# A router on unscaled rows, an output projection in two halves, and groups chosen by sorting

## The chip, the cores and the metric

The kernel runs on one core of a Trainium2 chip. The time is that of the device, in microseconds (us), lower is better. Engines are called PE (TensorE), DVE (VectorE), ACT (ScalarE), POOL (GpSimd) and SP (SyncE, which here only issues DMAs).

## What is computed

One step of a layer for 256 prompt tokens and 8 sample tokens of width 1024. Two mixers (RWKV-7 time mixing and a convolution module) give `merged`, which is projected and added to the input; a mixture of experts follows. The part around the change, in the reference:

```python
y = merged.astype(xn.dtype) @ p['w_out']                    # mixers
h = x + mix
y = h + _moe(_rmsnorm(h, p['norm2_g']), p)

# _moe, xf = the normed rows
scores = jax.nn.sigmoid(xf @ p['w_router'])                 # 64 experts
biased = scores + p['e_bias']
grp = biased.reshape(n, 8, 8)
grp_score = jnp.sum(lax.top_k(grp, 2)[0], axis=-1)          # 8 groups
_, gidx = lax.top_k(grp_score, 4)                           # 4 groups stay
_, eidx = lax.top_k(jnp.where(emask, biased, -jnp.inf), 8)  # 8 experts of them
wsel = take(scores, eidx); gate = wsel / sum(wsel) * 2.5
routed = sum over the 8 experts of gate * (silu(x @ w_gate) * (x @ w_up)) @ w_down
shared = (silu(xf @ ws_gate) * (xf @ ws_up)) @ ws_down
```

with `_rmsnorm(x, g) = x * rsqrt(mean(x*x) + 1e-6) * g`. All arrays are float32; an expert has three matrices of 1 MB.

## The kernel before

The program is written with one instruction stream for each engine and semaphores between them (`wait_ge`, `note`, `link`; `link` also waits for its own instruction to end). There is no scheduler: the order in each stream is the order written. The matmul helper is line 1310, the activation helper line 1611, so most PE and ACT work shows under these two lines.

Tokens lie in three tiles: t = 0 and 1 with 128 prompt tokens each, t = 2 with the 8 samples; they are handled in the order `TAIL = (0, 2, 1)`. Behind the mixers comes this chain.

- `w_out`: for k = 0 to 5 PE waits for `merged_ready` of k and does `prompt_out(k, t)` for both tiles (two matmuls of 512 columns each), then k = 6 and 7 of tile 0 (signal `wo_mm` 1), the samples (`wo_mm` 2), then k = 6 and 7 of tile 1 (`wo_mm` 3). DVE makes `merged` (L1835 to L1845).
- DVE adds the input rows (`residual`, L826 and L831, signal `h2_ready`, 2 for a prompt tile and 4 for the samples); ACT takes the mean square and its root; DVE forms the reciprocal and the normed row times `norm2_g` (`normed`, L838, signal `x2_ready`), with columns rearranged so that the transposes read contiguous pieces.
- PE transposes the normed rows (`turn_tokens`, L489), ACT copies them to `x2T` (`x2t_ready`), and PE multiplies them with `wr`, the router weights (`route`). ACT takes the sigmoid (`sc`), DVE chooses four groups and eight experts (L853 to L879, signal `mk_ready`).
- In the meantime PE does the shared expert's gate and up products, `shared_gate_up(j, part)` for two halves j and two parts, from slot 3 of the weights. After `mk_ready` it computes each token's position in its expert's list; DVE writes one-hot lists (L894), PE turns them into row numbers (`index`), DVE rounds them (L907), POOL gathers the rows from `xg` (L1108).
- The expert loop runs over 32 pairs of experts. For each, PE transposes the gathered rows (L571), does gate and up, transposes the hidden rows (L602) and does the down product. The hidden rows are read there at every second float.

Weights lie in five slots of 3 MB. SP issues `load_item(part, slot)` (L392), part 0 gate, 1 up, 2 down, for slots 0 to 2 and slot 3's down after the mixers; slot 3 first holds the shared expert and gets its own gate and up weights when all four shared products are done (`shg_mm` 4). Slot 4 lies over `CS`, the input rows and the router's `wr` and `ebias`, and is loaded after `mk_ready`. In the loop SP waits for `h_mm` of a pair (its gate and up slots are free), issues the next ones, then waits for `yx_mm` (its down slots are free) and issues these.

Of the kernel before, what the change touches and what calls it, by code (L numbers as in the profile page):

```python
# [22 lines left out]
ALU = mybir.AluOpType  # L23
# [3 lines left out]
D = 1024  # L27
# [84 lines left out]
def layer_step(nc, A, out, stop=9):  # L112

    ctx = ExitStack()
    with ctx:
# [110 lines left out]
        ebias = top.take(NE)  # L226
        assert F.at <= TOTAL - 6144
# [194 lines left out]
        def moe_sp(sp):  # L422
# [5 lines left out]
            load_item(sp, 2, 3, expert_w(2, 3))  # L428
            sp.wait_ge(S['x2_ready'], 3)
# [3 lines left out]
            sp.dma_start(xg[NP:NT, :], x2p[0:NS, 2, :]).then_inc(S['x2_out'], 16)  # L433
            sp.wait_ge(S['mk_ready'], 1)
            for part in range(3):
                load_item(sp, part, 4, expert_w(part, 4))
# [3 lines left out]
            sp.dma_start(wsd, A['ws_down'][0].rearrange("(j p) d -> p j d", p=128)).then_inc(S['wsd_in'], 16)  # L440
# [43 lines left out]
        def moe_pe(pe, note, mm):  # L484
            def turn_tokens(t):
                r = tile_rows(t)
                pe.wait_ge(S['x2_ready'], TAIL.index(t) + 1)
# [14 lines left out]
            turn_tokens(0)  # L502
            turn_tokens(2)
            pe.wait_ge(S['wr_in'], 32)
            route(0)
            turn_tokens(1)
            route(2)
            note(route(1), 'rt_mm')

# [25 lines left out]
            pe.wait_ge(S[f'wgu_in{SHARED_SLOT}'], 32)  # L535
            shared_gate_up(0, 0)
            shared_gate_up(0, 1)
# [9 lines left out]
            shared_gate_up(1, 0, 0, KT // 2)  # L547
# [72 lines left out]
            shared_gate_up(1, 0, KT // 2, KT)  # L620
            index(1)
            shared_gate_up(1, 1, 0, KT // 2)
# [3 lines left out]
            shared_gate_up(1, 1, KT // 2, KT)  # L626
# [90 lines left out]
        def moe_act(act, note, link, fn):  # L717
            for n, t in enumerate(TAIL):
                r = tile_rows(t)
                act.wait_ge(S['h2_ready'], (2, 6, 8)[n])  # L720
                link(fn(flat(CS)[0:r, 0:D], xrow[0:r, t, :], ACT.Square, accum_out=stat[0:r, 9 + t:10 + t]), 'act_chain')
                note(fn(stat[0:r, 12 + t:13 + t], stat[0:r, 9 + t:10 + t], ACT.Sqrt, scale=1.0 / D,
                        bias=K['rms_eps'][0:r, :]), 'h2std_ready')
            for n, t in enumerate(TAIL):
                r = tile_rows(t)
                for h in range(2):
                    act.wait_ge(S['x2t_mm'], 2 * n + h + 1)
                    note(fn(x2T[:, 4 * h:4 * h + 4, 128 * t:128 * t + r],
                            B[2 * t + h][:, :].rearrange("p (k c) -> p k c", k=4)[:, :, 0:r], ACT.Copy), 'x2t_ready')
            act.wait_ge(S['rt_mm'], 1)  # L730
            act.wait_ge(S['sc_ready'], 1)
            for t in range(3):
# [1421 lines left out]
```

## Time and profile before

| | |
|---|---|
| median of 3 runs | 1085.85 us (1083.43 to 1086.27) |
| profiled execution | 1085.97 us |
| its span, first to last instruction | 1084.2 us |
| mean granted clock of TensorE | 0.943 of 2.4 GHz |
| busy: PE, DVE, POOL, ACT | 953.9, 534.3, 361.9, 230.3 us |
| moved by DMA | 295.67 MB |

The span runs from the first to the last instruction of the profiled execution; its time holds 1.8 us more. An engine's busy time is a sum over stages with different limits. A granted clock of 1.00 is 2.4 GHz, 0.50 is 1.2 GHz.

### The profile page before, as it was taken

To read this page: it belongs to the slowest core of one execution; us is meant where nothing else is said; L and a number is where in the kernel's file an instruction comes from. 1 tells how busy PE (TensorE), PEld (TensorE's weight loads), DVE (VectorE), ACT (ScalarE), POOL (GpSimd) and SP (SyncE) were. 2 spreads that over 40 slices of the span, in tenths; PEclk is the share of its full clock that TensorE was granted. 3 is DMA by queue.
4 is the path that set the end of the run, shared out by engine and by line. 5 is a ranking of instruction groups with operands and counts; after the bars stand their busy time and mean duration, and the time that the engine had idled before them with its cause. 6 is when DMAs were issued, how large, how long until landed. Compare 5 with 4: busy or idle time off the path is not lost. (4 is left out here: it accounts for less than half of the span.)

```text
span 1084.2 us, 17780 instructions
## 1 busy us (share of the span) xinstructions
PE 953.9 (88%) x7237; PEld 568.7 (52%) x7237; DVE 534.3 (49%) x1035; ACT 230.3 (21%) x476; POOL 361.9 (33%) x393
## 2 busy tenths in 40 slices
PE   5999999999999987788989889988887879879896
PEld 4878777877887775357434333333333333323231
DVE  2158848866895869835133121111113353425585
ACT  3241134116113411530111011211111111111012
POOL 0049808933990795001111110101103232412230
PEclk9999999999999999889999898898988989889899
DMA  8545254434525183394999999999999999999821
GB/s 233 172 134 182 83 166 136 147 102 145 189 97 151 51 305 115 138 386 149 378 415 421 420 414 418 407 412 409 404 417 407 414 392 397 403 420 401 345 89 42
DMA packets 90780, 295.67 MB, mean 273 GB/s; under 512 B 19602, under 2 KB 50900, under 8 KB 65847
## 3 DMA queue, kind: packets, MB, share of 16 engines
q1 hardware_dynamic: 72503, 254.02, 61.3%
q0 software_dynamic: 18192, 40.46, 9.9%
q8 instruction: 60, 0.98, 0.4%
q14 instruction: 25, 0.20, 0.1%
HBM read 284.12 MB, written 36.30 MB: 296 GB/s over the span
## 5 line engine op out<-in xcount | busy, mean ns | idle before, releaser
L1310 PE MATMUL bank<-big 64*64 64x64 f32 (+5 forms) x6794 | 895.5, 363 | 105.8 <-DMA big<-in_w_up 60.4
L1310 PEld LDWEIGHTS bank<-big 64*64 64x64 f32 (+2 forms) x6794 | 517.3, 151 | 434.2 <-issue 344.3
L1611 ACT ACTIVATE big<-bank 128x512 f32<-128x512 f32 (+7 forms) x283 | 121.4, 450 | 688.1 <-PE bank L1310 387.4
L1108 POOL DMA_INDIRECT big<-xg,big x32 | 33.3, 1041 | 457.1 <-PE bank L571 373.6
L2105 POOL TENSOR_SCALAR big<-big 128x256 f32<-128x256 f32 x120 | 132.4, 1104 | 1.7
L935 DVE TENSOR_TENSOR big<-big,bank 128x256 f32<-128x256 f32 x32 | 13.5, 421 | 232.2 <-ACT big L1611 232.2
L2117 POOL TENSOR_TENSOR big<-big 128x256 f32<-128x256 f32 x120 | 94.4, 787 | 0.3
L1901 DVE SCALAR_TENSOR_TENSOR big<-big 128x256 f32<-128x256 f32 x120 | 79.2, 660 | 4.1
L1001 DVE SCALAR_TENSOR_TENSOR big<-big 128x1024 f32<-128x1024 f32 (+1 forms) x48 | 61.5, 1280 | 25.5 <-DMA big<-yrows,big 22.7
L1123 POOL DMA_INDIRECT big<-yrows,big x48 | 52.0, 1084 | 54.0 <-DVE big L1001 29.7
L1611 ACT ACTIVATE big<-big 128x272 f32<-128x272 f32 (+8 forms) x104 | 48.2, 508 | 47.4 <-DVE big L826 11.9
L944 DVE COPY big<-bank 128x512 f32<-128x512 f32 x32 | 22.1, 692 | 63.6 <-PE bank L1310 63.6
L2101 POOL TENSOR_SCALAR big<-big 128x256 f32<-128x256 f32 x4 | 2.2, 550 | 147.8 <-DVE big L1879 147.8
L1611 ACT ACTIVATE big<-bank,big 128x272 f32<-128x272 f32 x50 | 23.1, 486 | 111.7 <-PE bank L1310 111.7
L571 PEld LDWEIGHTS bank<-big 128*128 128x128 f32 x256 | 27.6, 142 | 27.4 <-issue 27.4
L1611 ACT ACT_TABLE_LOAD x30 | 38.5, 1283 | 1.3 <-PEq L2146 0.7
L571 PE MATMUL bank<-big 128*128 128x128 f32 x256 | 35.2, 281 | 2.2 <-DMA big<-xg,big 2.2
L1818 DVE SCALAR_TENSOR_TENSOR big<-bank,big 128x272 f32<-128x272 f32 x26 | 12.9, 496 | 45.5 <-ACT big L1611 45.5
L988 DVE TENSOR_TENSOR big<-big,bank 128x512 f32<-128x512 f32 (+1 forms) x36 | 24.6, 684 | 18.8 <-PE bank L1310 15.7
L1150 POOL DMA_INDIRECT yrows<-big x26 | 27.4, 1055 | 7.9 <-issue 7.9
L602 PEld LDWEIGHTS bank<-big 128*128 128x128 f32 x64 | 10.2, 206 | 26.9 <-issue 26.9
L1954 DVE TENSOR_TENSOR big<-bank,big 128x512 f32<-128x512 f32 x20 | 13.8, 692 | 14.1 <-PE bank L1310 14.1
(163 smaller groups left out, 408.0 us busy)
## 6 DMA issues: line engine op xcount, KB each, us to landing
big<-in_w_gate SPq DMA_DIRECT2D x64, 1024.0 KB, 16.3
big<-in_w_up SPq DMA_DIRECT2D x64, 1024.0 KB, 22.5
big<-in_w_down SPq DMA_DIRECT2D x64, 1024.0 KB, 14.3
big<-in_w_in SPq DMA_DIRECT2D x29, 1024.0 KB, 5.4
yrows<-big POOLq DMA_DIRECT2D x32, 512.0 KB, 3.4
big<-in_w_out SPq DMA_DIRECT2D x2, 2048.0 KB, 16.6
big<-in_state_wkv SPq DMA_DIRECT2D x32, 64.0 KB, 2.3
out_wkv_s<-big SPq DMA_DIRECT2D x32, 64.0 KB, 4.0
```

The costliest lines, as they stand in the source:

```text
L571: ins = nc.tensor.transpose(ps_x[h][:, 128 * (k % 4):128 * (k % 4) + 128], xe[q % NXE][:, 128 * k:128 * k + 128], ident)
L944: note(v.tensor_copy(ye[q % NYE][:, 512:1024], ps_y[1][:, :]), 'ye_dve')
L988: note(v.tensor_tensor(x, x, comb_bank(q, n)[0:r, :], AD), 'cb_sum')
L1001: note(v.scalar_tensor_tensor(out=xrow[0:r, t, :], in0=early[k % NEB][0:r, :], scalar=gate8e[0:r, t, j:j + 1], in1=xrow[0:r, t, :], op0=M, ...
L1108: pool.indirect_dma_start(out=x[0:n, :], out_offset=None, in_=xg, in_offset=bass.IndirectOffsetOnAxis(ap=idxu[0:n, col:col + 1], axis=0), ...
L1123: pool.indirect_dma_start(out=early[k % NEB][0:r, :], out_offset=None, in_=yrows[0:PASS, :], in_offset=bass.IndirectOffsetOnAxis(ap=rows[0 ...
L1150: pool.indirect_dma_start(out=yrows[0:PASS, :], out_offset=bass.IndirectOffsetOnAxis(ap=rowsu[:, c:c + 1], axis=0), in_=ye[q % NYE], in_of ...
L1310: return nc.tensor.matmul(out_, lhsT=lhsT, rhs=rhs, start=start, stop=stop)
L1611: return nc.scalar.activation(out_, in_, f, **kw)
L1901: note(v.scalar_tensor_tensor(out=acc, in0=u, scalar=cw, in1=acc, op0=M, op1=AD), 'tap')
L2105: note(gp.tensor_scalar(TP[:, w % 3, :], u, cw, None, ALU.mult), 'tapm')
L2117: note(gp.tensor_tensor(acc, acc, TP[:, w % 3, :], ALU.add), 'tapm')
```

## The change

- The router's transposes take the residual rows themselves, before the norm (`turn_raw`, every eighth column: `xrow[0:r, t, k:D:KT]`), as soon as they are there. The gain `norm2_g` is multiplied into `wr` once (`gcol`, a new small DMA), and the token's factor is the `scale` of the sigmoid. The normed rows are still made, and are transposed and copied a second time for the shared expert, behind the router.
- `w_out`: twelve steps in a written order, in which tile 0 gets all eight k and tile 1 four, then the samples, then tile 1's other four. DVE does tile 0's norm ahead of the samples' residual. ACT writes its squares to `x2p` and no longer to `CS`.
- The four groups are chosen by a sort (`max`) of the eight group scores, a fill of the lower four of the sorted with a low number, and `match_replace`, in place of all pairwise comparisons; one addition masks the experts.
- Of the shared products fewer come before the positions and more between the indices.
- SP loads parts 0 and 1 of expert 4 and `wsd` earlier, each when its place is free.

```diff
@@ -426,18 +427,20 @@
                 for part in range(3):
                     load_item(sp, part, e, expert_w(part, e))
             load_item(sp, 2, 3, expert_w(2, 3))
+            sp.wait_ge(S['h2_ready'], 8)
+            load_item(sp, 0, 4, expert_w(0, 4))
             sp.wait_ge(S['x2_ready'], 3)
             sp.dma_start(grow, A['normf_g'].rearrange("(a d) -> a d", a=1).partition_broadcast(128)) \
               .then_inc(S['grow_in'], 16)
             sp.dma_start(xg[0:NP, :].rearrange("(t p) d -> p t d", p=128), x2p[:, 0:2, :]).then_inc(S['x2_out'], 16)
             sp.dma_start(xg[NP:NT, :], x2p[0:NS, 2, :]).then_inc(S['x2_out'], 16)
+            load_item(sp, 1, 4, expert_w(1, 4))
+            sp.dma_start(wsd, A['ws_down'][0].rearrange("(j p) d -> p j d", p=128)).then_inc(S['wsd_in'], 16)
             sp.wait_ge(S['mk_ready'], 1)
-            for part in range(3):
-                load_item(sp, part, 4, expert_w(part, 4))
+            load_item(sp, 2, 4, expert_w(2, 4))
             sp.wait_ge(S['shg_mm'], 4)
             load_item(sp, 0, 3, expert_w(0, 3))
             load_item(sp, 1, 3, expert_w(1, 3))
-            sp.dma_start(wsd, A['ws_down'][0].rearrange("(j p) d -> p j d", p=128)).then_inc(S['wsd_in'], 16)
             for q in range(NPAIR):
                 after = [e for e in (2 * q, 2 * q + 1) if e + NSLOT < NE]
                 if after:
@@ -482,9 +485,18 @@
         def moe_pe(pe, note, mm):
+            def turn_raw(t):
+                r = tile_rows(t)
+                pe.wait_ge(S['h2_ready'], (2, 8, 6)[t])
+                for k in range(KT):
+                    ins = nc.tensor.transpose(B[2 * t + k // 4][:, 128 * (k % 4):128 * (k % 4) + r],
+                                              xrow[0:r, t, k:D:KT], ident[0:r, 0:r])
+                    if k % 4 == 3:
+                        note(ins, 'x2t_mm')
+
             def turn_tokens(t):
-                pe.wait_ge(S['x2_ready'], TAIL.index(t) + 1)
+                pe.wait_ge(S['x2_ready'], 1 + (0, 2, 1)[t])
@@ -499,13 +511,13 @@
                              k == 0, k == KT - 1)
                 return ins
 
-            turn_tokens(0)
-            turn_tokens(2)
-            pe.wait_ge(S['wr_in'], 32)
+            for t in TAIL:
+                turn_raw(t)
             route(0)
-            turn_tokens(1)
             route(2)
             note(route(1), 'rt_mm')
+            for t in TAIL:
+                turn_tokens(t)
 
             sw = slot_w[SHARED_SLOT]
 
@@ -533,8 +545,9 @@
                 note(ins, 'shd_mm')
 
             pe.wait_ge(S[f'wgu_in{SHARED_SLOT}'], 32)
+            pe.wait_ge(S['x2t_ready'], 12)
             shared_gate_up(0, 0)
-            shared_gate_up(0, 1)
+            shared_gate_up(0, 1, 0, 2)
             pe.wait_ge(S['mk_ready'], 1)
 
             for t in range(3):
@@ -544,7 +557,7 @@
             for s in range(3):
                 ins = mm(ps_pos[:, 192:256], K['ones'], MK[:, s, :], s == 0, s == 2)
             note(ins, 'pos_mm')
-            shared_gate_up(1, 0, 0, KT // 2)
+            shared_gate_up(0, 1, 2, 4)
             pe.wait_ge(S['rout_ready'], 1)
             pe.wait_ge(S['sc_ready2'], 3)
 
@@ -617,13 +630,13 @@
                 note(ins, 'yx_mm')
 
             index(0)
-            shared_gate_up(1, 0, KT // 2, KT)
+            shared_gate_up(0, 1, 4, KT)
             index(1)
-            shared_gate_up(1, 1, 0, KT // 2)
+            shared_gate_up(1, 0)
             index(2)
             pe.wait_ge(S['cnt_ready'], 1)
             turn(0)
-            shared_gate_up(1, 1, KT // 2, KT)
+            shared_gate_up(1, 1)
 
             def turn_gates(q):
 
@@ -715,23 +728,35 @@
 
 
         def moe_act(act, note, link, fn):
-            for n, t in enumerate(TAIL):
+            def squares(t):
                 r = tile_rows(t)
-                act.wait_ge(S['h2_ready'], (2, 6, 8)[n])
-                link(fn(flat(CS)[0:r, 0:D], xrow[0:r, t, :], ACT.Square, accum_out=stat[0:r, 9 + t:10 + t]), 'act_chain')
+                act.wait_ge(S['h2_ready'], (2, 8, 6)[t])
+                link(fn(x2p[0:r, t, :], xrow[0:r, t, :], ACT.Square, accum_out=stat[0:r, 9 + t:10 + t]), 'act_chain')
                 note(fn(stat[0:r, 12 + t:13 + t], stat[0:r, 9 + t:10 + t], ACT.Sqrt, scale=1.0 / D,
                         bias=K['rms_eps'][0:r, :]), 'h2std_ready')
-            for n, t in enumerate(TAIL):
+
+            def turned_tokens(n, t):
                 r = tile_rows(t)
                 for h in range(2):
                     act.wait_ge(S['x2t_mm'], 2 * n + h + 1)
                     note(fn(x2T[:, 4 * h:4 * h + 4, 128 * t:128 * t + r],
                             B[2 * t + h][:, :].rearrange("p (k c) -> p k c", k=4)[:, :, 0:r], ACT.Copy), 'x2t_ready')
+
+            squares(0)
+            squares(2)
+            turned_tokens(0, 0)
+            squares(1)
+            turned_tokens(1, 2)
+            turned_tokens(2, 1)
             act.wait_ge(S['rt_mm'], 1)
             act.wait_ge(S['sc_ready'], 1)
+            act.wait_ge(S['x2_ready'], 3)
             for t in range(3):
                 r = tile_rows(t)
-                note(fn(sc[0:r, t, :], ps_rt[0:r, 64 * t:64 * t + 64], ACT.Sigmoid), 'sc_ready2')
+                note(fn(sc[0:r, t, :], ps_rt[0:r, 64 * t:64 * t + 64], ACT.Sigmoid, scale=stat[0:r, 6 + t:7 + t]),
+                     'sc_ready2')
+            for n, t in enumerate(TAIL):
+                turned_tokens(3 + n, t)
             for j in range(2):
                 act.wait_ge(S['shg_mm'], 2 * j + 1)
                 note(fn(sgs[:, j, :], ps_sh[j][:, 0:NT], ACT.Sigmoid), 'shs_ready')
@@ -833,22 +858,23 @@
 
             def normed(t):
                 r = tile_rows(t)
-                dve.wait_ge(S['h2std_ready'], TAIL.index(t) + 1)
+                dve.wait_ge(S['h2std_ready'], (1, 3, 2)[t])
                 link(v.reciprocal(stat[0:r, 6 + t:7 + t], stat[0:r, 12 + t:13 + t]), chain)
                 link(v.scalar_tensor_tensor(
                     out=x2p[0:r, t, :].rearrange("q (k p) -> q p k", k=KT),
                     in0=xrow[0:r, t, :].rearrange("q (p k) -> q p k", k=KT), scalar=stat[0:r, 6 + t:7 + t],
                     in1=grow[0:r, :].rearrange("q (p k) -> q p k", k=KT), op0=M, op1=M), 'x2_ready')
 
+            dve.wait_ge(S['wr_in'], 48)
+            link(v.tensor_tensor(wr, wr, gcol.unsqueeze(2).broadcast_to([128, KT, NE]), M), chain)
             residual(0)
+            normed(0)
             residual(2)
-            normed(0)
             residual(1)
             normed(2)
             normed(1)
             note(v.memset(sc, 0.0), 'sc_ready')
 
-            dve.wait_ge(S['wr_in'], 32)
             dve.wait_ge(S['sc_ready2'], 3)
             link(v.tensor_tensor(bi, sc, ebias.unsqueeze(1).broadcast_to([128, 3, NE]), AD), chain)
             for t in range(3):
@@ -856,21 +882,17 @@
                     ins = v.max(out=m8[:, 8 * t + q, :], in_=bi[:, t, 8 * q:8 * q + 8])
             link(ins, chain)
             link(v.tensor_tensor(gs.rearrange("p t g -> p (t g)"), m8[:, :, 0], m8[:, :, 1], AD), chain)
-            other = gs.unsqueeze(2).broadcast_to([128, 3, 8, 8])
-            own = gs.unsqueeze(3).broadcast_to([128, 3, 8, 8])
-
-            link(v.tensor_tensor(G2, other, own, ALU.is_equal), chain)
-            link(v.tensor_tensor(G2.rearrange("p t a b -> p t (a b)"), G2.rearrange("p t a b -> p t (a b)"),
-                                 K['lower_group'].unsqueeze(1).broadcast_to([128, 3, 64]), M), chain)
-            link(v.tensor_tensor(G1, other, own, ALU.is_gt), chain)
-            link(v.tensor_tensor(G1, G1, G2, AD), chain)
-            link(v.tensor_reduce(gm, G1, AX.X, AD), chain)
-            link(v.tensor_scalar(gm, gm, 3.5, None, ALU.is_lt), chain)
-            link(v.tensor_scalar(gpen, gm, 1e30, -1e30, M, AD), chain)
+            for t in range(3):
+                ins = v.max(out=m8b[:, t, :], in_=gs[:, t, :])
+            link(ins, chain)
+            link(v.memset(m8b[:, :, 4:8], -3e38), chain)
+            for t in range(3):
+                ins = v.match_replace(out=gm[:, t, :], in_to_replace=m8b[:, t, :], in_values=gs[:, t, :],
+                                      imm_value=-3e38)
+            link(ins, chain)
+            link(v.tensor_scalar(gpen, gm, -2e38, -1e30, ALU.is_ge, M), chain)
             by_group = lambda x: x.rearrange("p t (g c) -> p t g c", g=8)
-            wide = lambda x: x.unsqueeze(3).broadcast_to([128, 3, 8, 8])
-            link(v.tensor_tensor(by_group(bm), by_group(bi), wide(gm), M), chain)
-            link(v.tensor_tensor(by_group(bm), by_group(bm), wide(gpen), AD), chain)
+            link(v.tensor_tensor(by_group(bm), by_group(bi), gpen.unsqueeze(3).broadcast_to([128, 3, 8, 8]), AD), chain)
             for t in range(3):
                 link(v.max(out=m8b[:, t, :], in_=bm[:, t, :]), chain)
                 link(v.match_replace(out=rp[:, t, :], in_to_replace=m8b[:, t, :], in_values=bm[:, t, :],
@@ -1290,6 +1312,7 @@
             sp.dma_start(grow, A['norm2_g'][0:1, :].partition_broadcast(128)).then_inc(S['grow_in'], 16)
             sp.dma_start(wr, A['w_router'][0].rearrange("(p k) e -> p k e", k=KT)).then_inc(S['wr_in'], 16)
             sp.dma_start(ebias, A['e_bias'][0:1, :].partition_broadcast(128)).then_inc(S['wr_in'], 16)
+            sp.dma_start(gcol, A['norm2_g'][0].rearrange("(p k) -> p k", k=KT)).then_inc(S['wr_in'], 16)
             after_sample_step(NG - 1)
             after_group(NG - 1)
 
@@ -1584,20 +1607,16 @@
                              k == 0, k == KT - 1)
                 return ins
 
-            for k in range(KT - 2):
+            for t, k in ((0, 0), (1, 0), (0, 1), (0, 2), (1, 1), (1, 2), (0, 3), (0, 4), (1, 3), (0, 5), (0, 6), (0, 7)):
                 pe.wait_ge(S['merged_ready'], k + 1)
-                for t in range(2):
-                    prompt_out(k, t)
-            for k in range(KT - 2, KT):
-                pe.wait_ge(S['merged_ready'], k + 1)
-                ins = prompt_out(k, 0)
+                ins = prompt_out(k, t)
             note(ins, 'wo_mm')
             for k in range(KT):
                 for i in range(4):
                     ins = mm(B[4][32 * i:32 * i + NS, 0:QD], MA[:, k, NP + 1:NCOL:2], w_out_sb[:, k, QD * i:QD * i + QD],
                              k == 0, k == KT - 1)
             note(ins, 'wo_mm')
-            for k in range(KT - 2, KT):
+            for k in range(4, KT):
                 ins = prompt_out(k, 1)
             note(ins, 'wo_mm')
             moe_pe(pe, note, mm)
```

Two waits of DVE and POOL for `x2t_mm` go from 6 to 12, and `gcol` gets its place behind `ebias`.

## Rows read from the trace of the kernel before

**Rows 1.** Stretches of the span; columns: us, busy time by engine, clock, DMA share, GB/s.

```profile
474.66:513.30 38.64, 32.29 (x182) 28.52 (x183) 20.32 (x80) 7.71 (x17) 3.13 (x3) 0.87 0.58 216
513.30:533.97 20.67, 20.54 (x104) 8.36 (x103) 3.92 (x13) 2.24 (x5) 0.99 (x1) 1.00 0.95 374
533.97:1010.00 476.03, 413.99 (x1860) 169.47 (x1862) 137.14 (x296) 69.22 (x143) 93.31 (x88) 0.91 1.01 409
```

**Rows 2.** Two stretches of 3 us, same columns.

```profile
531.00:534.00 3.00, 3.00 (x15) 0.86 (x12) 0.83 (x3) 0.03 (x1) 0.00 (x0) 1.00 0.91 377
534.00:537.00 3.00, 2.91 (x20) 1.98 (x21) 2.42 (x9) 1.64 (x3) 0.99 (x1) 1.00 0.71 218
```

**Rows 3.** Timeline of SP's queue: start, us, line, transfer, count.

```profile
496.65 0.34 SPq L392 DMA_DIRECT2D big<-in_w_gate  x1
...
514.22 0.44 SPq L440 DMA_DIRECT2D big<-in_ws_down  x1
521.05 0.33 SPq L392 DMA_DIRECT2D big<-in_w_gate  x1
...
533.97 0.80 SPq L392 DMA_DIRECT2D big<-in_w_down  x2
```

**Rows 4.** Stretches of PE's chain, columns as in rows 1.

```profile
475.13:478.54 3.41, 1.10 (x9) 0.86 (x9) 3.34 (x5) 2.07 (x5) 0.00 (x0) 1.00 1.02 423
...
479.37:482.84 3.47, 3.47 (x18) 3.47 (x17) 1.54 (x2) 0.20 (x1) 0.00 (x0) 0.50 1.02 331
...
484.68:488.11 3.43, 3.43 (x34) 3.32 (x34) 0.00 (x0) 1.88 (x2) 0.00 (x0) 0.87 0.73 299
488.11:495.28 7.17, 7.17 (x32) 5.74 (x31) 6.13 (x41) 0.81 (x4) 0.00 (x0) 1.00 0.00 2
496.68:499.00 2.32, 2.32 (x19) 2.30 (x20) 1.82 (x7) 0.00 (x0) 0.00 (x0) 1.00 0.50 120
500.70:501.50 0.80, 0.80 (x8) 0.77 (x7) 0.05 (x2) 0.00 (x0) 0.00 (x0) 1.00 0.95 399
508.81:513.30 4.49, 4.49 (x18) 3.81 (x19) 0.00 (x0) 1.20 (x2) 0.99 (x1) 0.62 0.09 18
```

**Rows 5.** Timeline of all engines: start, us, engine, line, count, idle time before.

```profile
460.18 0.44 DVE L1845 TENSOR_TENSOR big<-big 128x272 f32<-128x272 f32 x1
...
466.00 0.19 PEld L1310 LDWEIGHTS bank<-big 128*128 128x128 f32 x1 [0.24 <-issue]
...
475.11 1.29 DVE L826 TENSOR_TENSOR big<-bank,big 128x512 f32<-128x512 f32 x2
...
475.13 1.10 PE L489 MATMUL bank<-big 128*128 128x128 f32 x8 [0.47 <-DVE big L838]
...
478.71 1.98 DVE L838 SCALAR_TENSOR_TENSOR big<-big 128x1024 f32<-128x1024 f32 x1
...
484.79 0.60 ACT L1611 ACTIVATE big<-bank 128x512 f32<-128x512 f32 x1 [0.25 <-PE bank L489]
...
488.63 0.36 DVE L853 TENSOR_TENSOR big<-big 128x192 f32<-128x192 f32 x1 [7.61 <-ACT big L1611]
...
491.03 0.36 DVE L862 TENSOR_TENSOR big<-big 128x192 f32<-128x192 f32 x1
...
494.21 0.23 DVE L875 MAX8 big<-big 128x8 f32<-128x64 f32 x1
...
496.68 9.97 PE L1310 MATMUL bank<-big 128*128 128x64 f32 x60 [1.40 <-DVE big L879]
...
501.50 0.16 DVE L907 TENSOR_SCALAR big<-bank 128x1 uint32<-128x1 f32 x1 [0.75 <-PE bank L1310]
```

**Rows 6.** The page's costliest groups: busy us, mean ns, idle time before.

```profile
L571 PEld LDWEIGHTS bank<-big 128*128 128x128 f32 x256 | 27.6, 142 | 27.4 <-issue 27.4
...
L571 PE MATMUL bank<-big 128*128 128x128 f32 x256 | 35.2, 281 | 2.2 <-DMA big<-xg,big 2.2
...
L602 PEld LDWEIGHTS bank<-big 128*128 128x128 f32 x64 | 10.2, 206 | 26.9 <-issue 26.9
```

More of the change, by code:

```diff
@@ L226, in layer_step @@
         ebias = top.take(NE)
+        gcol = top.take(KT)
         assert F.at <= TOTAL - 6144
@@ L1049, in rows_and_gates @@
                 dve.wait_ge(S['x2_out'], 32)
-                dve.wait_ge(S['x2t_mm'], 6)
+                dve.wait_ge(S['x2t_mm'], 12)
                 v.memset(early[2], 0.0)
@@ L1115, in moe_pool @@
             pool.wait_ge(S['yrows_in'], 16 * (NPAIR + 1))
-            pool.wait_ge(S['x2t_mm'], 6)
+            pool.wait_ge(S['x2t_mm'], 12)
             def early_rows(k):
```

## Prediction

> **What bounds the kernel now.** First the stretches of the span. From 533.97 us to 1010 us the DMA share is 1.01 at 409 GB/s while PE is busy for 413.99 of 476.03 us [rows 1]: the expert loop waits for weights, and what it still has to fetch is fixed. So the end moves only if the stream of weights starts to run without a hole earlier. In the stretch before, 513.30 to 533.97, the share is 0.95, and its hole lies at the end: 0.91 and then 0.71 in 531 to 537 [rows 2]. SP's own rows say why: at 521.05 it sends the gate and up weights that pair 0 has freed, and then nothing until the down weights at 533.97, right after which pair 1's gate and up weights follow [rows 3]. The queue is empty by then, so that issue starts the unbroken stream, and PE gives its signal (`yx_mm` of pair 0). From 513.30 to 533.97 PE is busy for 20.54 of 20.67 us [rows 1]. So what counts is when PE starts pair 0, now at 513.30; each microsecond gained before that should be one at the end, and nothing else here reaches it.
>
> Then PE from the end of `w_out` (474.66) to 513.30. It is busy for 32.29 of 38.64 us at a mean clock of 0.87 [rows 1]. Its pieces: router of tile 0, 3.47 us at a clock of 0.50; routers of tiles 2 and 1, 3.43 us at 0.87; two shared products, 7.17 us; positions, 2.32 us; one index, 0.80 us; first gather's transposes and half a shared product, 4.49 us at 0.62 [rows 4]. Between them PE waits for the norms (DVE's 1.98 us each), for `mk_ready` (1.40 us before 496.68) and for the gather [rows 5].
>
> **The change, part by part.**
>
> *Order of `w_out`.* A step (one k of one tile) is four records 0.43 us apart (0.19 of weight load and 0.24 between [rows 5]), 1.72 us. The 16 steps stay 16. Tile 0 ends two of them, 3.4 us, sooner; tile 1 still ends at 474.66. The last merge ends at 460.62 [rows 5]; step (0,7), the twelfth, comes at about 462.2, so it doesn't wait. Worth on the path: nothing in itself, but tile 0's residual, square and norm, and the samples', now end under tile 1's last four steps. DVE now waits for tile 0's root ahead of the samples' residual; by estimate 1.29 (residual), 3 (square and root), 1.98 (norm) and 1.8 (samples), 8 of the 10.3 us that tile 1 and the samples still take. If a merge were late, each microsecond would go to the end of `w_out`.
>
> *Scaling `wr` by `gcol`.* One DVE pass over 512 columns, 0.7 us as two such additions take 1.29 [rows 5], in DVE's idle time after 460.62; and one 4 KB DMA sent before a wait of SP that lasts until 424. Nothing, with 3 us of cover.
>
> *Raw transposes.* They need only the residuals: tile 0's can start at 474.7, tile 1's when DVE has added its two halves (1.29 us, so 476.0). What they read is new: every eighth float of a row, 32 bytes apart. No row shows that. Contiguous, eight take 1.10 us [rows 5], the last one 0.28 of it as L571's do [rows 6], so 0.12 a step. The nearest row with a step is L602, whose source steps by two floats: its weight load takes 206 ns where L571's contiguous one takes 142 [rows 6]. Lower bound 0.12 (no cost); upper bound, the 0.064 us growing in proportion to the distance (seven times as far): 0.12 + 0.45 = 0.57. I take L602's own, 0.18: 24 x 0.18 = 4.4 us, so PE is through at 479.1, and ACT's copies and tile 1's square fit beneath.
>
> The SBUF page of the Trainium skill ("SBUF — State Buffer", in Door 1: The DMA port swizzle) says that reads are fast inside a 16-byte line and that each access that crosses to a new line pays, so four floats is as far as one strides for free. The trace agrees that even two floats apart costs 64 ns; by lines touched, 32 bytes apart would pay that three times.
>
> *Routers on raw rows.* Before: 3.47 + 3.43 = 6.90 us, more than half of it at the low clock (1.2 GHz). The clock fell after 475.13 to 478.54, where PE did 1.10 us of transposes and waited, and came back to 2.4 GHz inside 484.68 to 488.11 (0.87) [rows 4]. All at full clock: 2.32 us for 18 such steps is 0.129 each, 2.1 a tile, 1.4 for the samples, 5.5 in all; all low: 3.47 x 2 + 1.7 = 8.6. I take 7.3, nearest to before's: the route follows transposes again. `rt_mm` at 486.4, against 488.1.
>
> *Normed transposes, now behind the router.* 24 x 0.12 = 2.9 us, and the last copy 0.6 (ACT's 0.60 [rows 5]): shared products start at 489.85. This is new on the path; before they started with `rt_mm`. Then one product, 7.17 / 2 = 3.59, and a quarter of one, 0.90: PE comes to the positions at 494.34. (ACT's sigmoids now wait for `x2_ready` as well, and these copies stand behind them; the norms end at about 481, 5 us before `rt_mm`.)
>
> *Choice of groups.* Out: 491.03 to 494.21, nine operations, 3.2 us. In: three sorts, a fill, three replacements, a comparison and one 192-wide addition: at most 0.23 us for each small one (a sort of 64) and 0.36 for the wide one [rows 5], 2.2 one after the other, some 1.8 with the overlap of three in a row. DVE started at 488.63, 0.5 after `rt_mm`, and PE's wait on its L879 ended at 496.68 [rows 5], 8.0 later. Now it starts at 486.9 and needs 6.6: 493.5. That is 0.8 before PE comes. So of 1.4 us saved only 0.55 count; the rest is under the shared product.
>
> *From positions to pair 0.* 2.32 to 496.66; DVE adds (0.36) and writes a one-hot (0.52), 497.6, under a quarter product; index, 498.4; half a product 1.79 and an index, 501.0; a whole product and an index, 505.4. The first gather's transposes start 7.3 us after their index now (501.50 to 508.81 [rows 4, 5]): 505.75, so PE waits 0.35. Transposes 1.0, last product 3.59: 510.35. Now 513.30: **2.95 us earlier**. The 4.49 us at 0.62 become 2.8 for the same work, as PE has no 2 us hole before them; I count that in.
>
> *DMAs.* Two parts of expert 4 and `wsd`, 3 MB, move from 496.65 and 514.22 [rows 3] into a stretch in which the share is 0.00 [rows 4]. SP now waits for `h2_ready` and `x2_ready` ahead of them; behind these waits stand only the `normf` row and the copies to `xg`, which wait for the same norm, and start behind 1 MB more (2.5 us), done at about 490, before the first gather. Taking `wsd` out of 513 to 534 only widens the hole at 533, as PE gives the signal: nothing. Should the queue not run dry there, up to 2.5 us more.
>
> **Sum.** Profiled 1085.97 (span 1084.2 and 1.8 around it), 0.1 above the median of the three runs: 1085.97 - 2.95 = 1083.0 us.
>
> **Rivals.**
> 1. *Strided reads cost nothing and the clock holds.* Transposes 2.9, routers 5.5: `rt_mm` at 483.05, 3.35 us better than above: 6.3 in all, 1079.7. For it: where PE's next load is prefetched a longer load is hidden. Against: the clock fell here before. In part (either one) it gives 1081 to 1082.
> 2. *A weight load pays for every separate piece of a row that it touches,* so that 32 bytes apart cost three times L602's excess, 0.31 a step: 7.4 us instead of 4.4. The gain shrinks to nothing: 1086.0. This is where the skill's SBUF page would put it.
> 3. *They cost in proportion to the distance,* 0.57 a step: 13.7 us. PE is through at 488.4 and everything comes 9.3 later than in my sum, 6.3 behind now: 1092. It decides from 0.30 a step (no gain) and is slower by 0.3% from 0.44.
> 4. *The clock falls again during the second set of transposes* and the shared product after it runs at 0.50, as at 508.81 to 513.30, where that cost 1.7 us [rows 4]: 1084.7. The page "TensorE: Matmul & The Clock Gate" (Part 4: PE-mode transpose) of the Trainium skill says that transposes don't count as work for the clock; the trace shows a fall only after transposes together with a wait.
> 5. *The gain doesn't reach the end:* the stream has slack elsewhere: 1085.9.
>
> **Chances.** Mine 0.35, first rival 0.31, second 0.15, third 0.08, fourth 0.07, fifth 0.04. What a measurement can tell is about 0.3%, 3.3 us. Faster by more: the first rival and the upper quarter of mine, 0.40. Slower by more: the third and some accident, 0.10. Between: 0.50. Mine alone runs from 1081.5 to 1084.5; the range takes in the first rival and the second, 1079.7 to 1087.2, and leaves the third out.
>
> **What would show it.** Right: raw transposes at 0.18 us each from 474.7; `rt_mm` near 486.4; positions starting when PE comes, near 494.3, with `mk_ready` before it; pair 0 near 510.4; a hole of the DMA queue that still ends with the down weights, near 531. Wrong: a transpose above 0.3 us, a clock of 0.50 after 488, `merged_ready` waits inside `w_out`, or a DMA share under 1 after 536.

## The result and the profile after

The changed kernel takes 1079.85 us (median of 13 executions, 1076.66 to 1082.65), the kernel before, on the same chip, 1086.27 (13, 1083.27 to 1088.78): a ratio of 0.9938, 95% interval 0.9926 to 0.9950. Forecast were 1083.0, a gain of 2.95 us; measured are 6.4. The profiled execution takes 1079.23, its span 1077.4 (before 1085.97 and 1084.2).

PE's chain after, by stretches; columns as in [rows 1] (us, busy time of PE, its weight loads, DVE, ACT and POOL, clock, DMA share, GB/s):

```profile
474.64:477.58 2.94, 2.94 (x25) 2.80 (x24) 2.71 (x4) 2.27 (x5) 0.00 (x0) 1.00 1.02 424
477.58:482.24 4.66, 4.66 (x51) 4.48 (x49) 3.10 (x4) 2.58 (x6) 0.00 (x0) 1.00 1.01 422
482.24:484.90 2.66, 2.66 (x26) 2.23 (x25) 1.70 (x21) 2.21 (x8) 0.00 (x0) 1.00 0.96 385
484.90:485.73 0.83, 0.00 (x0) 0.03 (x1) 0.76 (x10) 0.69 (x2) 0.00 (x0) 1.00 1.02 395
485.73:490.28 4.55, 4.55 (x21) 3.87 (x22) 4.03 (x24) 0.39 (x1) 0.00 (x0) 1.00 1.02 422
...
506.16:526.75 20.59, 20.45 (x102) 8.26 (x103) 3.91 (x13) 2.24 (x5) 0.99 (x1) 1.00 0.83 323
526.75:1000.00 473.25, 405.67 (x1842) 167.41 (x1842) 135.50 (x295) 68.82 (x142) 92.76 (x87) 0.92 1.00 408
```

These are, in order, the raw transposes, the routers, the normed transposes, the wait for ACT's last copy, the shared products ahead of the positions, pair 0 and the stream. Pair 0 starts at 506.16, before at 513.30 [rows 1]. The clock is 1.00 in every stretch up to 526.75; in the same place before there were stretches at 0.50 and 0.62 [rows 4]. The last row is as before: the stream is full.

Some rows of the timeline after (start, us, engine, line, count, idle before), which answer to [rows 3] and [rows 5]:

```profile
460.21 0.69 DVE L869 TENSOR_TENSOR big<-big 128x512 f32<-128x512 f32 x1
464.25 1.29 DVE L851 TENSOR_TENSOR big<-bank,big 128x512 f32<-128x512 f32 x2 [3.35 <-PE bank L1333]
...
470.60 1.77 DVE L856 TENSOR_TENSOR big<-bank,big 8x256 f32<-8x256 f32 x4
...
485.56 0.31 DVE L886 MAX8 big<-big 128x8 f32<-128x8 f32 x3
...
487.18 0.23 DVE L897 MAX8 big<-big 128x8 f32<-128x64 f32 x1
...
489.62 0.33 SPq L393 DMA_DIRECT2D big<-in_w_down  x1
506.16 0.33 SPq L393 DMA_DIRECT2D big<-in_w_gate  x1
...
526.75 0.80 SPq L393 DMA_DIRECT2D big<-in_w_down  x2
...
971.50 0.52 SPq L393 DMA_DIRECT2D big<-in_w_gate  x1
```

`mk_ready` (the signal that the experts are chosen) comes at 489.62, 0.66 before PE asks for it; the group choice takes 485.56 to 487.18, 1.6 us instead of 3.2. Slot 3's load goes out 7.2 us earlier than before (506.16; 513.37 before), pair 0's down weights too (526.75; 533.97 in [rows 3]), and the span is 6.8 shorter.

### The profile page after: what moved, and what is told of

Read it like the earlier page. It is cut to its first block and busy times, and to the rows that moved or that the text cites. A ratio compares the mean times of both kernels' runs of the same rounds, so it can differ in the third digit from the quotient of the medians.

```text
span 1077.4 us, 17839 instructions
## 1 busy us (share of the span) xinstructions
PE 946.8 (88%) x7261; PEld 565.6 (52%) x7261; DVE 533.6 (50%) x1039; ACT 232.2 (22%) x482; POOL 363.4 (34%) x393
## 5 line engine op out<-in xcount | busy, mean ns | idle before, releaser
L1630 ACT ACTIVATE big<-bank,big 128x272 f32<-128x272 f32 (+2 forms) x53 | 23.8, 476 | 112.3 <-PE bank L1333 112.3
L615 PEld LDWEIGHTS bank<-big 128*128 128x128 f32 x64 | 10.2, 206 | 25.7 <-issue 25.7
```

Of the source, the lines that this page charges most:

```text
L1630: return nc.scalar.activation(out_, in_, f, **kw)
```

## The experiments

The theory to be tried is that PE's clock decides here: the changed kernel leaves PE without a long wait between `w_out` and pair 0, so everything there runs at 2.4 GHz, and strided transposes cost nothing. The rivals are that the gain is the work saved on DVE (groups), or the transfers sent earlier, or the order of `w_out`. The runs were on several chips, on which the kernel before took 1086.27 (after), 1087.62 (x1 to x4), 1087.33 (x5 to x8), 1088.99 (x9 to x11) and 1087.81 us (x12); so runs are compared by their ratios. For each the table gives the median (executions) and the ratio to the kernel before. From the profiled execution it gives the end of `w_out` on PE, SP's issue of slot 3's load (PE's progress, before the long stream), the time from the one to the other, and the span. The end of `w_out` alone differs by 2.1 us (473.4 to 475.5) between kernels that are alike up to there, so what a run does to PE's chain is read from the column "between".

| run | median us | ratio, 95% | end of `w_out` | slot 3's load | between | span |
|---|---|---|---|---|---|---|
| before | 1086.27 (13) | 1 | 474.7 | 513.4 | 38.7 | 1084.2 |
| after | 1079.85 (13) | 0.9938, 0.9926 to 0.9950 | 474.8 | 506.2 | 31.4 | 1077.4 |
| x1_router_normed | 1088.59 (10) | 1.0030, 1.0010 to 1.0051 | 473.6 | 512.9 | 39.3 | 1083.1 |
| x2_groups_before | 1083.56 (6) | 0.9958, 0.9937 to 0.9980 | 475.1 | 507.5 | 32.4 | 1081.5 |
| x3_sp_before | 1079.36 (5) | 0.9930, 0.9909 to 0.9950 | 475.4 | 506.8 | 31.4 | 1081.5 |
| x4_wout_before | 1086.06 (10) | 0.9990, 0.9963 to 1.0016 | 474.7 | 506.9 | 32.2 | 1080.6 |
| x5_before_filled | 1085.36 (10) | 0.9977, 0.9956 to 0.9998 | 473.6 | 508.8 | 35.1 | 1084.0 |
| x6_hole | 1096.91 (5) | 1.0091, 1.0059 to 1.0122 | 475.1 | 519.4 | 44.3 | 1095.0 |
| x7_hole_filled | 1085.42 (10) | 0.9989, 0.9970 to 1.0008 | 475.1 | 510.4 | 35.3 | 1084.3 |
| x8_no_second_set | 1087.05 (10) | 0.9997, 0.9983 to 1.0012 | 475.5 | 512.3 | 36.8 | 1085.4 |
| x9_no_second_filled | 1081.79 (5) | 0.9933, 0.9910 to 0.9956 | 475.4 | 506.3 | 30.9 | 1079.3 |
| x10_tail_filled | 1078.66 (4) | 0.9906, 0.9876 to 0.9935 | 474.4 | 505.8 | 31.4 | 1076.9 |
| x11_wout_before_filled | 1081.73 (6) | 0.9931, 0.9907 to 0.9955 | 474.0 | 506.4 | 32.5 | 1079.4 |
| x12_tail_filled_less | 1079.19 (6) | 0.9926, 0.9902 to 0.9950 | 473.4 | 504.7 | 31.4 | 1074.0 |

**One part undone at a time.** x1: the router works on the normed rows again, with one set of transposes and no scaling of `wr`; all else as changed.

```diff
             for t in TAIL:
-                turn_raw(t)
+                turn_tokens(t)
             route(0)
             route(2)
             note(route(1), 'rt_mm')
-            for t in TAIL:
-                turn_tokens(t)
```

> The changed kernel with its router back on normed rows: one set of transposes, no factor in the sigmoid, the rest as changed. Chain theory (what PE gains before pair 0 arrives at the end, one for one): PE waits for the norms of tiles 2 and 1, which end at 478.3 and 480.5, then has tile 1's transposes and the routers, 4.7 us at 2.4 GHz and up to 8 if the wait drops the clock to 1.2 GHz; the shared products then start at once. The positions start 3.4 to 6.1 us later than in the changed kernel, SP's load of slot 3 (506.16 there) comes at 509.5 to 512.3, and the span is 1081 to 1083.5. Transfer theory (the 3 MB of weights moved into the empty queue carry the gain): under 1 us lost, span 1077.4 to 1078.4.

Slot 3's load comes at 512.9, 0.6 beyond the late end of what was expected. From the end of `w_out` it takes 39.3 us, 8.0 more than in the changed kernel and 0.6 more than before, so the whole gain is gone though PE has 24 transposes less to do. Its stretches (columns as above):

```profile
474.00:478.00 4.00, 1.14 (x13) 0.81 (x11) 3.90 (x6) 2.82 (x7) 0.00 (x0) 0.97 1.00 414
478.00:482.00 4.00, 2.75 (x14) 2.75 (x14) 1.41 (x2) 1.33 (x3) 0.00 (x0) 0.50 1.02 426
482.00:486.00 4.00, 4.00 (x27) 3.88 (x27) 0.00 (x0) 1.16 (x1) 0.00 (x0) 0.50 1.00 386
```

PE is busy for 1.14 of 4 us while it waits for norms; then the clock is 0.50, and stays there past 494, though PE is busy without a break from 482.

x2 takes the old group choice back, and nothing else:

```diff
-            for t in range(3):
-                ins = v.max(out=m8b[:, t, :], in_=gs[:, t, :])
...
+            link(v.tensor_tensor(G2, other, own, ALU.is_equal), chain)
...
+            link(v.tensor_tensor(by_group(bm), by_group(bm), wide(gpen), AD), chain)
```

> The changed kernel with the choice of groups as before (pairwise comparisons). Chain theory: DVE reaches mk_ready about 1.4 us later, at 491.0; PE was there at 490.28, so 0.7 of it is seen: slot 3's load at 506.9, span 1078.1. If DVE's chain set the time all through: 1.4, 1078.8. If it is hidden altogether: 1077.4.

Between the end of `w_out` and slot 3's load it is 1.0 us more, where 0.7 was expected of this run and the prediction had 0.55; PE waits 0.78 us for `mk_ready`, and the clock stays at 1.00. By the ratios it is 0.0020, 2.2 us, above the changed kernel, with intervals that overlap.

x3 sends the transfers in the old order:

```diff
-            sp.wait_ge(S['h2_ready'], 8)
-            load_item(sp, 0, 4, expert_w(0, 4))
...
-            load_item(sp, 1, 4, expert_w(1, 4))
...
-            load_item(sp, 2, 4, expert_w(2, 4))
+            for part in range(3):
+                load_item(sp, part, 4, expert_w(part, 4))
```

(and `wsd` behind slot 3's load).

> The changed kernel with SP's order as before: expert 4 behind mk_ready, wsd behind slot 3. Chain theory: the loads are not what PE waits for, slot 3's load stays at 506.2 and the span within 0.8 us of 1077.4, the 0.8 if the first gather meets expert 4's 3 MB and PE waits for it. Transfer theory: at least 2.5 us lost (wsd's 1 MB at 420 GB/s inside the stream), span 1080 or more.

The ratio is 0.0008 below that of the changed kernel, and the time between is the same, 31.4 us: the earlier transfers are worth nothing that can be measured. The rival of the transfers falls. (The profiled execution is the slowest of the five; its span is long behind slot 3's load.)

x4 takes the old order of `w_out` back:

```diff
-            for t, k in ((0, 0), (1, 0), (0, 1), (0, 2), (1, 1), (1, 2), (0, 3), (0, 4), (1, 3), (0, 5), (0, 6), (0, 7)):
+            for k in range(KT - 2):
                 pe.wait_ge(S['merged_ready'], k + 1)
-                ins = prompt_out(k, t)
+                for t in range(2):
+                    prompt_out(k, t)
+            for k in range(KT - 2, KT):
+                pe.wait_ge(S['merged_ready'], k + 1)
+                ins = prompt_out(k, 0)
...
-            for k in range(4, KT):
+            for k in range(KT - 2, KT):
```

> The changed kernel with PE's order in w_out as before (tile 0 ends two steps later, DVE's order as changed). Chain theory: tile 0's residual, root and norm then hold up the samples' and tile 1's residuals, to about 475.6 and 477.0 in place of 472.4 and 476.1; the raw transposes end 0.4 us later; span 1077.8, and 1079 to 1081 if the short waits of PE between the transposes are enough to drop the clock. If the order of w_out carried the gain by itself: its 3.4 us, 1080.8.

In the profiled execution the time between is 0.8 longer, where 0.4 was expected, and the clock is 1.00 from 474 to slot 3's load. But the ten executions fall apart: five take 1081.07 to 1084.03 at a mean clock of 0.946 to 0.951, five take 1088.09 to 1091.83 at 0.940 to 0.944. PE's rows in the profiled one (start, us, engine, line, count, idle before):

```profile
474.52 1.05 PE L492 MATMUL bank<-big 128*128 128x128 f32 x8
475.75 1.04 PE L492 MATMUL bank<-big 8*128 8x8 f32 x8 [0.18 <-DVE big L856]
477.07 1.16 PE L492 MATMUL bank<-big 128*128 128x128 f32 x8 [0.28 <-DVE big L851]
```

Two short waits, 0.18 and 0.28 us, stand between the sets, which the new order closes. In this execution they did not lower the clock; whether they do so in the slower five is tried in x11.

**The clock by itself.** A filler is one unused matmul, two records of 0.43 us each, in a bank that is free there: `mm(ps[1][:, :], ident, const[:, 0:512])`. x5 is the kernel *before* with two fillers between tile 0's and the samples' transposes, and two ahead of the first gather's:

```diff
             turn_tokens(0)
+            filler(2)
             turn_tokens(2)
...
             pe.wait_ge(S['cnt_ready'], 1)
+            filler(2)
             turn(0)
```

> The kernel before, with two matmuls of 512 columns, whose result nobody reads, put into each of PE's two waits (behind tile 0's transposes, 476.2 to 478.5, and ahead of the first gather's transposes, 506.6 to 508.8). Clock theory (PE's waits drop the clock to 1.2 GHz, and that is over half of what the change gained): the clock stays at 1.00 from 475 to 515; routers and transposes save about 2.9 us, the gather's stretch 1.5; span about 1080. If the transposes lower the clock whatever stands between them, or the clock had no part: 1084.2.

Work that nobody needs brings slot 3's load 4.6 us forward, to 508.8; 1.0 of this is an earlier end of `w_out`, and 3.6 are gained behind it, half of what the change gained there; so at least this much can be had by the clock alone. The clock was expected to hold throughout, but it still falls once, behind PE's wait for `mk_ready`. Stretches of x5, and the wait:

```profile
490.00:494.00 4.00, 2.60 (x19) 2.08 (x18) 3.52 (x18) 0.00 (x0) 0.00 (x0) 1.00 0.10 16
494.00:498.00 4.00, 4.00 (x17) 3.22 (x16) 2.19 (x7) 0.00 (x0) 0.00 (x0) 0.62 0.95 391
...
492.52 7.69 PE L1316 MATMUL bank<-big 128*128 128x64 f32 x37 [1.40 <-DVE big L885]
```

The kernel before has the same wait, 1.40 us [rows 5], and its clock stayed at 1.00 behind it, so a wait of this length is not always followed by a fall; what decides it, no run here shows. The median is 2.0 us under the kernel before (interval 0.2 to 4.8), less than the 3.6; the profiled span, expected near 1080, hardly moves, since the late rounds took 3.7 us more.

x6 makes the changed kernel wait as before: tile 1's raw transposes wait for all norms, which they don't need. x7 is x6 with four fillers in the hole.

```diff
             for t in TAIL:
+                if t == 1:
+                    filler(4)                       # x7 only
+                    pe.wait_ge(S['x2_ready'], 3)    # x6 and x7
                 turn_raw(t)
```

> The changed kernel, in which PE also waits for the last norm (480.5) ahead of tile 1's raw transposes: a hole of 4.0 us. Clock theory: 4.0 us for the wait and 2 to 4 more, since the routers behind it run at 1.2 GHz: slot 3's load at 512 to 514, span 1083 to 1085. If the clock has no part: 4.0, span 1081.4.

> The same wait, with four matmuls of 512 columns ahead of it, 3.4 us, whose result nobody reads. Clock theory: the clock stays at 1.00, the wait costs its 4.0 us and no more: slot 3's load at 510.2, span 1081.4, 2 to 4 us under the run with the empty hole. If the clock has no part: the same as with the empty hole.

Stretches of x6, with PE's rows from the wait on, then of x7:

```profile
478.00:482.00 4.00, 1.25 (x6) 1.25 (x7) 2.85 (x4) 0.28 (x4) 0.00 (x0) 0.84 1.01 420
482.00:486.00 4.00, 4.00 (x21) 3.88 (x20) 0.00 (x0) 2.39 (x3) 0.00 (x0) 0.50 1.01 400
486.00:490.00 4.00, 4.00 (x28) 3.79 (x27) 0.00 (x0) 0.00 (x0) 0.00 (x0) 0.50 1.02 425
...
480.75 1.97 PE L492 MATMUL bank<-big 128*128 128x128 f32 x8 [3.80 <-DVE big L865]
482.52 8.92 PE L1335 MATMUL bank<-big 128*128 128x64 f32 x48
```

```profile
478.00:482.00 4.00, 3.77 (x17) 1.98 (x16) 2.88 (x4) 0.62 (x3) 0.00 (x0) 1.00 1.01 422
482.00:486.00 4.00, 4.00 (x45) 3.82 (x43) 0.00 (x0) 1.91 (x3) 0.00 (x0) 1.00 1.02 389
486.00:490.00 4.00, 3.17 (x31) 2.77 (x30) 2.53 (x29) 2.90 (x9) 0.00 (x0) 1.00 1.01 415
...
476.86 3.70 PE L1340 MATMUL bank<-big 128*128 128x512 f32 x8
480.79 1.16 PE L492 MATMUL bank<-big 128*128 128x128 f32 x8 [0.23 <-DVE big L870]
481.79 4.82 PE L1340 MATMUL bank<-big 128*128 128x64 f32 x48
```

The 48 router matmuls take 8.9 us in x6 and 4.8 in x7, with PE busy throughout in both. The wait itself costs 3.9 us (between: 35.3 in x7, 31.4 after), and x7 sends slot 3's load at 510.4, where 510.2 was expected; the clock that falls behind it costs 9.0 more (44.3 and 35.3), 11.5 in the medians. This is the main finding.

The fall was expected to cost 2 to 4 us, since only the routers were taken to run at 1.2 GHz. But the clock stays at 0.50 for some 20 us, from 480.7 to 501.2, though PE is busy without a break from 480.75 to 496. How long a fall lasts differs from run to run: the two between `w_out` and pair 0 in the kernel before last 7 and 3 us, that in x5 3, in x8 (below) 14, in x1 17. What sets this no run here shows, so the price of a wait can't be read from the wait alone.

x8 leaves out the second set of transposes, which the change had put on PE's path, to see what it costs; the shared expert then works on unscaled rows, so its part of the result is another.

```diff
             note(route(1), 'rt_mm')
-            for t in TAIL:
-                turn_tokens(t)
```

x9 is x8 with three fillers more:

```diff
             shared_gate_up(0, 1, 0, 2)
+            filler(3)
             pe.wait_ge(S['mk_ready'], 1)
```

> The changed kernel without the second set of transposes and copies: the shared products read the unscaled rows (so the shared expert's norm is left out). It asks what the 3.5 us cost that the change put on PE behind the router. Chain theory: mk_ready (489.6) and the first gather then set PE's order; slot 3's load at 503.6 and the span 2.5 us lower, 1074.9. If PE's work were all that counts: 3.5, 1073.9. If DVE's chain alone counted: 0.7, 1076.7.

> The changed kernel without the second set of transposes, as in the run before it (the shared expert works on the unscaled rows, so its part of the result is another), and with three pairs of unused 512-column matmuls (2.6 us at the full clock) ahead of PE's wait for mk_ready. Clock theory (what was lost there is the clock alone, because PE waited 2.7 us): the granted clock stays at 1.00 from 486 to 506, slot 3's gate and up weights are sent at 503.5 to 504.5 instead of 512.3, median 1077 to 1079, 8 to 10 us below that run. Rival (the unscaled rows or the different order of ACT's copies cost it): slot 3's weights stay near 512 and the median near 1087.

Stretches of x8, with PE's wait, then of x9:

```profile
486.00:490.00 4.00, 1.62 (x8) 1.04 (x6) 3.49 (x24) 0.39 (x1) 0.00 (x0) 1.00 1.03 427
490.00:494.00 4.00, 3.65 (x19) 3.60 (x20) 2.33 (x9) 0.00 (x0) 0.00 (x0) 0.65 1.00 393
494.00:498.00 4.00, 4.00 (x13) 3.41 (x12) 2.25 (x9) 0.00 (x0) 0.00 (x0) 0.50 0.34 139
...
490.35 10.20 PE L1328 MATMUL bank<-big 128*128 128x64 f32 x36 [2.73 <-DVE big L896]
```

```profile
486.00:490.00 4.00, 4.00 (x14) 2.12 (x12) 3.52 (x24) 0.39 (x1) 0.00 (x0) 1.00 1.02 424
490.00:494.00 4.00, 3.59 (x26) 3.00 (x25) 3.43 (x12) 0.00 (x0) 0.00 (x0) 1.00 1.01 406
494.00:498.00 4.00, 4.00 (x23) 3.57 (x23) 2.69 (x13) 0.00 (x0) 1.15 (x1) 1.00 0.26 107
```

Less work made the kernel slower, by 5.5 us between the end of `w_out` and slot 3's load and by 0.0059 (6.4 us) in the ratios, where all three expectations had it faster: in x8 PE comes early to its wait for `mk_ready`, idles 2.7 us, and works at 0.50 after it. With fillers the clock holds, and the time between is 30.9 us, 0.5 under the changed kernel. The expected 503.5 to 504.5 for x9 was worked out wrongly: `mk_ready` comes 15.0 us after the raw transposes' start in the changed kernel and in x9 alike, and there PE came to it 0.66 late, so leaving the second set out can gain no more than this 0.66. The other 2.8 of its 3.49 us are hidden under DVE's choice of experts. The median, expected at 1077 to 1079, is 1081.79, with a ratio as the changed kernel's.

**The old order of `w_out`, filled.** x11 is x4 with one filler:

```diff
             for t in TAIL:
+                if t == 1:
+                    filler(1)
                 turn_raw(t)
```

> The changed kernel with the order of w_out as before, and one pair of unused matmuls (0.86 us) ahead of tile 1's raw transposes, to close the short waits of PE between the three sets. Clock theory (the executions of that order near 1090 are those in which these short waits lower the clock): all executions lie within 1079 to 1084, median near 1081.5, no second cluster. Rival (the second cluster has another cause, later in the program): about half of them stay near 1090.

All six executions lie within 1078.23 to 1083.07, at a clock of 0.948 to 0.951: there is no second cluster. The clock theory's range holds but for one execution that is faster still. That the cluster of x4 comes from these waits is so made likely, and not shown: if half of the executions fell into it, six would miss it by chance once in 64 times, x11 ran on another chip than x4, and there is no profile of an execution near 1090.

**The late rounds.** From the down weights of pair 0 to the gate weights that SP sends near 972 (971.50 after) it takes 443.6 to 444.9 us in the profiles of all 14 kernels, so what PE gains early arrives there to within 1.3 us. From there to the end it takes 104 to 111 us, and this is where the profiles differ most beyond their early part. x10 and x12 put fillers at the head of two late rounds, where PE waits for sums of DVE.

```diff
             for q in range(NPAIR):
                 if q + 3 < NPAIR:
                     index(q + 3)
+                filler({NPAIR - 4: 2, NPAIR - 2: 6}.get(q, 0))    # x12: 4 for 6
                 if q >= FIRST + 2:
```

> The changed kernel with unused 512-column matmuls in two of PE's waits late in the expert loop: two pairs at the head of the fifth last round of the loop (28), six pairs at the head of the second round before the last (30). Clock theory: the granted clock stays at 1.00 from 1010 to 1025, where it was 0.69 and 0.62, the group that starts near 1014.4 takes 9.3 us instead of 11.4, and the median falls by 1.5 to 3 us, to 1077 to 1078.5. Rival (the late rounds wait for DVE's sums and the gathers of rows, not for PE): the clock is 1.00 as well, but the end stays within 0.5 us of the changed kernel; should the fillers outlast the waits, it comes up to 1 us later.

> As the run with the filled waits late in the loop, but with four pairs of unused matmuls in place of six in the second round before the last, so that PE comes to that round's sums before DVE frees them and never holds them up. Clock theory: the granted clock is 1.00 from 1010 to 1025, or falls for a short part of it if the 1 to 2 us that stay open are too much; median 1077.5 to 1079, 1 to 2.5 us below the changed kernel. Rival (fillers there are worth nothing): 1079.5 to 1081.

The same group of 28 records, first in the kernel after, then in x12 (timeline):

```profile
1014.41 11.39 PE L1333 MATMUL bank<-big 128*128 128x512 f32 x28 [5.46 <-DVE big L966]
```

```profile
1013.09 9.28 PE L1338 MATMUL bank<-big 128*128 128x512 f32 x28 [1.67 <-DVE big L971]
```

This is 2.1 us less, and the last 104 us of x12 are the shortest seen; its profiled execution is also the fastest of its six, so this may be chance in part. In x10 PE had work throughout 1010 to 1015, but the six fillers outlast the wait: the next group starts at 1025.2, where it started at 1025.7 after, and 0.4 of these 0.5 us x10 already had at slot 3's load. The medians, 1078.66 and 1079.19, lie just outside what the clock theory expected (1077 to 1078.5, 1077.5 to 1079). The ratios, 0.9906 and 0.9926, lie 0.0032 and 0.0012 below the changed kernel's, with intervals that overlap its own: both beat the kernel before, but that they beat the changed one isn't shown.

## Why the prediction was right and wrong

- **What bounds the kernel:** right. Pair 0 starts 7.1 us earlier, the span is 6.8 shorter; every run that moved slot 3's load moved the weights near 972 by as much, to within 1.3 us, so the fifth rival falls. The hole of the DMA queue still ends with the down weights (526.75).
- **Raw transposes, 0.18 us a step, 4.4 us: wrong, the first term that was mis-sized.** They took 2.94 us, 0.12 a step, 1.5 less. Weight loads in the kernel after, by line (L492 raw, L501 normed, L615 hidden rows; ns min/median/max):

```profile
L492 PEld LDWEIGHTS bank<-big x24: 181/192/208, 474.2 to 477.4; 128*128 128x128 f32 x16, 8*128 8x128 f32 x8
```
```profile
L501 PEld LDWEIGHTS bank<-big x24: 135/141/197, 482.1 to 484.5; 128*128 128x128 f32 x16, 8*128 8x128 f32 x8
```
```profile
L615 PEld LDWEIGHTS bank<-big x64: 193/199/219, 519.2 to 1058.0; 128*128 128x128 f32 x64
```

  The load is longer, by some 50 ns at the median (192 and 141), where L602 had shown 64 by the means; the step isn't (0.12 and 0.11), as the first rival said: the loads, 2.80 us, run beside the matmuls, 2.94. The longer load shows only with the samples, whose matmul has eight columns: 1.04 us strided (x4's row above) against 0.66 contiguous, in x5:

```profile
477.52 0.66 PE L489 MATMUL bank<-big 8*128 8x8 f32 x8 [0.60 <-DVE big L844]
```

  The mistake was to add a load's excess to the step. The Trainium skill's SBUF page ("SBUF — State Buffer", Door 1: The DMA port swizzle) gives full bandwidth where two accesses fall on a 16-byte line, and has each new line pay. Here loads with two floats on a line (two apart) and with one (eight apart) take 199 and 192 ns, against 141 contiguous, so the trace differs from the page on both points: two on a line isn't free, and no price by lines is seen. The prediction took its 64 ns at two floats apart for agreement, though by the page that distance is free. The second and third rival fall.
- **Routers on raw rows, 7.3 us: wrong, the second term that was mis-sized.** They took 4.66, 2.6 less, all at 1.00; the forecast mixed in half of the old fall of the clock. The argument "the route follows transposes again" took transposes for the cause. x6 and x7 show that it is the wait: the same transposes, with the wait filled, keep 1.00. The bound at full clock, 5.5, was itself 0.8 too high: it was built on the positions' 0.129 us a record (5.5 us are 0.115 a record over the 48), and the routers' took 0.097 in the mean.
- **Together** these two terms are 4.1 us, and 2.95 + 4.1 is, to 0.1, the 7.1 that pair 0 gained. The first rival happened, in mechanism. That its 6.3 and 1079.7 meet the measured 6.4 and 1079.85 so closely is in part chance: the routers were 0.8 faster than it said, and of the 7.1 of pair 0 the medians show 6.4.
- **Normed transposes behind the router, 3.5 us:** right, 2.66 and 0.83 for the last copy. **The shared products to the positions:** right, 4.55 for 4.49. **From positions to pair 0:** right, 15.9 for 16.0.
- **The clock falling in the second set** (fourth rival): no. The page "TensorE: Matmul & The Clock Gate" of the Trainium skill (Part 4: PE-mode transpose) says that transposes don't count as work for the clock; here two dense sets, 2.94 and 2.66 us of nothing else, ran at 1.00. The second, with the 0.83 us of waiting behind it, is 3.49 us in which PE did only transposes or nothing, and no fall followed it in the changed kernel, x2, x3, x4, x7, x10, x11 or x12, whereas x8's wait of 2.73 us was followed by one. These rows do not bear the rule out; a longer set of transposes no run has.
- **Choice of groups:** the new choice takes 1.6 us (some 1.8 was forecast), and `mk_ready` comes 0.66 before PE asks (0.8 was forecast); undoing it cost 1.0 us up to slot 3's load, not 0.55.
- **Order of `w_out`, "nothing in itself":** near for the profiled execution (0.8 us in x4), but incomplete. Half of x4's executions are some 8 us slower than the other half; x4 and x11 make it likely that short waits of PE, which the new order closes, are the reason.
- **Transfers and the scaling of `wr`:** that they cost and gain nothing was right (x3; L869 takes 0.69 us, with 3.35 us of idle time behind it).

## What to carry to other kernels

Before pricing an operation on TensorE, look for the waits around it: in x6 a wait of 3.8 us cost 3.9 by itself and 9.0 more by the clock, so an edit that closes a wait can be worth several times the idle time, and one that opens a wait by taking work away can lose (x8). The price is not fixed: a wait of 1.4 us was followed by a fall in x5 and by none before, and a fall lasted from 3 to 20 us. A dearer weight load counts only where the matmul over it is too short to hide it. Fillers in a wait that can't be removed are a cheap test of how much of a loss is the clock.

## What was not expected of the hardware

- Removing 3.5 us of work from PE lengthened its way to slot 3's load by 5.5 us (x8), and adding four unused matmuls, 3.7 us, to x6 made the kernel 11.5 us faster (x7).
- Behind a fall the clock stayed at 0.50 for some 20 us in x6, most of it with PE busy without a break.
- A weight load with its source two or eight floats apart takes the same, 199 and 192 ns, against 141 contiguous.
